# Two modulation chunks at the layer seam, a reordered log-decay block, and a shared expert spread between the gathers

## The edit

In layer 1 the chunk list begins with two ada chunks, in ring slots 1 and 3, loaded when the last gate and up products of these slots' experts are done; their products run before the first modulation, into PSUM banks 4 and 5, and are copied between the squares of x. The list of slots is written out per layer. On ScalarE the sigmoid of the convolution comes ahead of the log decays, and the log decays of both streams are done function by function; on VectorE the end of the log decays moves behind the tenth tap. TensorE waits for the small weights (small_in) one projection unit later, and the rows it transposes have a semaphore of their own (vec_in). The four loads of the modulation bias move from ScalarE's queue to SyncE's. The shared expert's second stream, ten products ahead of the first gather before, is now four products there, two between the gathers and four behind them; its transposes follow the first pass's gate and up products, in other PSUM banks. VectorE writes the third bfloat16 part directly, without ScalarE's cast.

```diff
-def chunk_list(ada_chunks):
-    chunks = [("in", I_CONV), ("in", I_NAX), ("ada", 0), ("in", I_QK), ("ada", 1), ("in", I_V), ("ada", 2), ("in", I_GG)]
-    return chunks + [("ada", m) for m in range(3, ada_chunks)] + [("out", half) for half in range(OUT_CHUNKS)] + [("shared", 0)]
-
-
-CHUNKS = [chunk_list(ada_chunks) for ada_chunks in ADA_MADE]
+ADA_SEAM = 2
+
+
+def chunk_list(layer):
+    if layer == 0:
+        chunks = [("in", I_CONV), ("in", I_NAX), ("ada", 0), ("in", I_QK), ("ada", 1), ("in", I_V), ("ada", 2), ("in", I_GG)]
+    else:
+        chunks = [("ada", m) for m in range(ADA_SEAM)] + [("in", c) for c in (I_CONV, I_NAX, I_QK, I_V)]
+        chunks += [("ada", 2), ("in", I_GG)]
+    return (chunks + [("ada", m) for m in range(3, ADA_MADE[layer])] + [("out", half) for half in range(OUT_CHUNKS)]
+            + [("shared", 0)])
+
+
+CHUNKS = [chunk_list(layer) for layer in range(DEPTH)]
 AT = [{chunk: n for n, chunk in enumerate(chunks)} for chunks in CHUNKS]
 PRE = [len(chunks) for chunks in CHUNKS]
+SEAM_SLOTS = (1, 3, 2, 0)
+CHUNK_SLOTS = [[n % PRE_SLOTS for n in range(PRE[0])]]
+CHUNK_SLOTS += [[SEAM_SLOTS[n] if n < len(SEAM_SLOTS) else (2, 0, 1)[(n - len(SEAM_SLOTS)) % PRE_SLOTS] for n in range(PRE[layer])]
+                for layer in range(1, DEPTH)]
+assert all(slots[-3:] == [2, 0, 1] or layer == 0 for layer, slots in enumerate(CHUNK_SLOTS))
 ADA_IN = 3
+TAPS_BEFORE_DECAYS = 10
...
-        return (n + current[0]) % PRE_SLOTS
+        return CHUNK_SLOTS[current[0]][n]
...
-    N_SMALL, N_VEC, N_ATTN = 22, 8, 2 * HEADS + 2
+    N_SMALL, N_VEC, N_ATTN = 16, 14, 2 * HEADS + 2
...
-                if layer:
-                    experts_done(4)
-                dma_in(sp, bias_rows, A["b_ada"][layer, 0:4 * P * ADA_FIRST].rearrange("(r n) -> r n", n=P), s["norm_in"])
-                for i, name in enumerate(("norm_mix", "norm_ffn")):
-                    dma_in(sp, gains[KT * i:KT * (i + 1), :], A[name][layer].rearrange("(k n) -> k n", k=KT), s["norm_in"])
 
                 for n in range(PRE[layer]):
-                    if n < PRE_SLOTS and layer == 0:
+                    if n == (ADA_SEAM if layer else 0):
+                        if layer:
+                            experts_done(4)
+                        dma_in(sp, bias_rows, A["b_ada"][layer, 0:4 * P * ADA_FIRST].rearrange("(r n) -> r n", n=P), s["norm_in"])
+                        for i, name in enumerate(("norm_mix", "norm_ffn")):
+                            dma_in(sp, gains[KT * i:KT * (i + 1), :], A[name][layer].rearrange("(k n) -> k n", k=KT), s["norm_in"])
+                    earlier = [m for m in range(n) if pre_slot(m) == pre_slot(n)]
+                    if earlier:
+                        chunk_used(sp, earlier[-1])
+                    elif layer == 0:
                         sp.wait_ge(s["first_done"], pre_slot(n) + 1)
-                    elif n < PRE_SLOTS:
+                    elif CHUNKS[layer][n][0] == "ada":
+                        gate_up_done(sp, pre_slot(n))
+                    else:
                         experts_done(pre_slot(n))
                         if pre_slot(n) == 0:
                             sp.wait_ge(s["x_done"], len(QUARTERS) * layer)
-                    if n >= PRE_SLOTS:
-                        chunk_used(sp, n - PRE_SLOTS)
                     slot = ring[:, pre_slot(n), :]
...
                     else:
+                        sp.wait_ge(s["ada_kept"], past("ada_kept") + ADA_LATER)
+                        load_bias(sp, layer, ADA_FIRST, ADA_CHUNKS, s["bias_in"])
                         load_gate_up(sp, pre_slot(n), [A[w][layer] for w in ("sh_w_gate", "sh_w_up")], s["shared_in"],
                                      "(k p) n -> p k n")
                         load_down(sp, pre_slot(n), A["sh_w_down"][layer], s["shared_in"])
...
-                    if n == 1:
+                    if CHUNKS[layer][n] == ("in", I_NAX):
                         sp.wait_ge(s["const_set"], len(CONSTANTS))
 
                         for r0, r1, name in ((R_DW, R_DWB, "conv_dw"),):
-                            dma_in(sp, vec[r0:r1, :], A[name][layer], s["small_in"])
+                            dma_in(sp, vec[r0:r1, :], A[name][layer], s["vec_in"])
...
                         if layer:
                             experts_done(3)
+                            chunk_used(sp, AT[layer]["ada", 1])
...
 
                     if not earlier_in_slot(k) and expert_slot(k) == 4:
-                        sp.wait_ge(s["sh_gu"], past("sh_gu") + STREAMS)
+                        sp.wait_ge(s["sh_low"], past("sh_low") + 1)
...
         def ada_bank(m):
+            if current[0] and m < ADA_SEAM:
+                return bank(4 + m, 0, P)
             return bank(0 if m < ADA_IN else 5 if m == ADA_IN else 3, 0, P)
...
-                    if m == 0:
+                    if m == (ADA_SEAM if current[0] else 0):
                         pe.wait_ge(s["la_ready"], past("la_ready") + STREAMS)
-                    elif m != ADA_IN:
+                    elif m != ADA_IN and not (current[0] and m < ADA_SEAM):
                         pe.wait_ge(s["ada_kept"], past("ada_kept") + m)
...
                 else:
+                    for m in range(ADA_SEAM):
+                        ada_step(m)
                     modulation(0, 6)
-                    for st in range(STREAMS):
-                        turn_x(0, st)
+                    turn_x(0, 0)
+                    pe.wait_ge(s["ada_kept"], past("ada_kept") + ADA_SEAM)
+                    turn_x(0, 1)
...
-                pe.wait_ge(s["small_in"], past("small_in") + 16 * N_SMALL)
                 pe.wait_ge(s["vec_in"], past("vec_in") + 16 * N_VEC)
...
                 project(I_CONV, slice(4, 5))
                 pe.wait_ge(s["proj_kept"], past("proj_kept") + 1)
+                pe.wait_ge(s["small_in"], past("small_in") + 16 * N_SMALL)
                 for st2 in range(STREAMS):
                     mm(bank(st2), lrT[:, P * st2:P * (st2 + 1)], wg[:], start=True, stop=True).then_inc(s["z_shown"], 1)
                 project(I_NAX)
-                ada_step(0)
+                if layer == 0:
+                    ada_step(0)
                 project(I_QK)
-                ada_step(1)
+                if layer == 0:
+                    ada_step(1)
 
...
-                shared_gate_up(1, range(3, KT)).then_inc(s["sh_gu"], 1)
+                shared_gate_up(1, range(3, 4)).then_inc(s["sh_low"], 1)
+                shared_gate_up(1, range(4, 5))
...
                 gather(6, G[0], 0).then_inc(s["X_shown"], 1)
-                for st in range(STREAMS):
-                    pe.wait_ge(s["sh_act"], past("sh_act") + st + 1)
-                    a_in = acts[:, st, :].rearrange("t (p j) -> t j p", j=2)
-                    for j in range(2):
-                        last = nc.tensor.transpose(bank(4 + st, P * j, P * (j + 1)), a_in[:, j, :], ident[:])
-                    last.then_inc(s["sh_turned"], 1)
+                shared_gate_up(1, range(5, 6))
                 pe.wait_ge(s["X_kept"], past("X_kept") + 1)
                 gather(6, G[0], 1).then_inc(s["X_shown"], 1)
+                shared_gate_up(1, range(6, KT)).then_inc(s["sh_gu"], 1)
+                pe.wait_ge(s["sh_act"], past("sh_act") + 1)
+
+                def turn_shared():
+                    for st in range(STREAMS):
+                        pe.wait_ge(s["sh_act"], past("sh_act") + st + 1)
+                        a_in = acts[:, st, :].rearrange("t (p j) -> t j p", j=2)
+                        for j in range(2):
+                            last = nc.tensor.transpose(bank(SHARED_BANKS[st], P * j, P * (j + 1)), a_in[:, j, :], ident[:])
+                        last.then_inc(s["sh_turned"], 1)
...
-                pe.wait_ge(s["sh_kept"], past("sh_kept") + STREAMS)
...
                     if p == 0:
+                        turn_shared()
+                        pe.wait_ge(s["sh_kept"], past("sh_kept") + STREAMS)
                         shared_down()
                     else:
...
                 for u, (st, half) in enumerate(QUARTERS):
                     if layer:
...
                     at = 2 * st + half
                     nc.scalar.activation(hTf[:, 512 * u:512 * (u + 1)], x[:, st, 512 * half:512 * (half + 1)], ACT.Square,
                                          accum_out=half_ss[:, at:at + 1]).then_inc(s["square_done"], 1)
-
-                def keep_ada(m):
-                    act.wait_ge(s["ada_done"], past("ada_done") + m + 1)
-                    nc.scalar.copy(ada[:, (ADA_FIRST + m) % ADA_CHUNKS, :], ada_bank(m)).then_inc(s["ada_kept"], 1)
+                    if layer and u % 2:
+                        keep_ada(u // 2)
...
+                act.wait_ge(s["proj_kept"], past("proj_kept") + 5)
+                nc.scalar.activation(csig, ci[:, 2:4, :], ACT.Sigmoid).then_inc(s["conv_sig"], 1)
+                z = [la[:, st2, :, :].rearrange("p a n -> p (a n)") for st2 in range(STREAMS)]
```

(100 more changed lines are left out.)

## What the kernel has to compute

```python
def ada_mod(cvec, w_ada, b_ada):
    m = jax.nn.silu(cvec) @ w_ada + b_ada
    return jnp.split(m[..., None, :], 6, axis=-1)

def trunk_layer(x, cvec, lw, gla_s0, k_ctx, v_ctx):
    sh1, sc1, g1, sh2, sc2, g2 = ada_mod(cvec, lw['w_ada'], lw['b_ada'])
    h = rms_norm(x, lw['norm_mix']) * (1 + sc1) + sh1
    gq, gk, gv, gg, glr, conv_in, nq, nk, nv = jnp.split(h @ lw['w_in'], split_points, axis=-1)
    gla_o, gla_state = gla_mixer(gq, gk, gv, gg, glr, ...)      # log_a = log_sigmoid(lr @ w_gk + b_gk) / 16
    conv_o = conv_module(conv_in, ...)                          # a * sigmoid(b), then 31 taps along the tokens
    ...                                                         # neighbourhood attention
    x = x + g1 * (jnp.concatenate([gla_o, conv_o, na], axis=-1) @ lw['w_out'])
    h = rms_norm(x, lw['norm_ffn']) * (1 + sc2) + sh2
    return x + g2 * moe(h, ...)          # 64 experts, top 8 of them, and one shared expert of width 256
```

## Where the time went without the edit

| | |
|---|---|
| median of three runs | 1424.39 us (1424.26 to 1427.96) |
| the profiled execution | 1424.85 us |
| its span | 1423.0 us |
| TensorE busy, weight loads | 1327.8 us (93%), 697.4 us |
| VectorE, ScalarE, GpSimd busy | 555.9, 381.5, 122.3 us |
| DMA | 501.48 MB, 352 GB/s on average |

### One profiled run, no edit

One profiled execution on the slowest core, in us unless ns is written; L12 is line 12 of the kernel. 1 busy time (PEld: TensorE's weight loads), 2 busy tenths in 40 slices (PEclk: granted clock), 3 DMA queues, 4 the chain that ended last, 5 costly groups with the idle time before them and its releaser, 6 DMA issues.

```text
span 1423.0 us, 28709 instructions
## 1 busy us (share of the span) xinstructions
PE 1327.8 (93%) x11906; PEld 697.4 (49%) x11957; DVE 555.9 (39%) x1387; ACT 381.5 (27%) x695; POOL 122.3 (9%) x323
## 2 busy tenths in 40 slices
PE   5999999999999998998889999999999989899996
PEld 4675866444444443443356666644444434344342
DVE  3291656233333232332235638343333333323322
ACT  1414214222222222222123231332222222222221
POOL 7370600000000000000000024000000000000000
PEclk8999999999999999999989999999999999999998
DMA  9765995899999999999955775859999999999994
GB/s 350 260 214 200 385 345 236 322 394 420 421 420 420 420 420 421 420 420 420 375 204 176 269 259 192 329 215 364 422 420 421 420 420 420 421 420 421 420 420 179
DMA packets 110755, 501.48 MB, mean 352 GB/s; under 512 B 14992, under 2 KB 21020, under 8 KB 60956
## 3 DMA queue, kind: packets, MB, share of 16 engines
q1 hardware_dynamic: 110108, 498.49, 87.7%
q0 software_dynamic: 384, 1.05, 0.2%
q10 hardware_dynamic: 128, 0.03, 0.0%
HBM read 496.29 MB, written 3.24 MB: 351 GB/s over the span
## 4 chain that ended last, share of the span: by engine, by line
PE 72%; DMA 16%; SPq 4%; DVE 3%; ACT 2%; issue 2%; POOL 0%; ACTq 0%; DVEq 0%
PE ps L1136 22%; PE ps L1155 9%; DMA ring<-in_exp_w_up 8%; DMA extra<-in_exp_w_up 7%; PE ps L1114 7%; PE ps L1162 6%; PE ps L823 5%; PE ps L1006 4%; SPq L419 3%; PE ps L820 3%; PE ps L393 3%; PE ps L937 1%; PE ps L1069 1%; PE ps L765 1%; DMA ring<-in_w_ada 1%
## 5 line engine op out<-in xcount | busy, mean ns | idle before, releaser
L1136 PE MATMUL ps<-ring,h 128*32 128x512 f32 x2112 | 366.2, 612 | 26.2 <-DMA ring<-in_exp_w_up 16.7
L1155 PE MATMUL ps<-ring,work 128*32 128x512 f32 x1056 | 191.2, 598 | 1.7 <-ACT work L1552 1.7
L1136 PEld LDWEIGHTS ps<-ring,h 128*32 128x32 f32 x2112 | 101.6, 113 | 184.2 <-issue 184.2
L1136 PE MATMUL ps<-store,h 128*32 128x512 f32 x512 | 154.6, 622 | 12.6 <-DMA extra<-in_exp_w_up 12.6
L1114 PEld LDWEIGHTS ps<-tm,work 128*128 128x128 bf16 x2496 | 144.4, 98 | 44.3 <-issue 43.1
L1136 PE MATMUL ps<-extra,h 128*32 128x512 f32 x704 | 159.1, 599 | 2.0 <-issue 2.0
L1114 PE MATMUL ps<-tm,work 128*128 128x128 bf16 x2496 | 156.9, 219 | 0.3 <-ACT h L1528 0.3
L1948 DVE TENSOR_TENSOR work<-work,ps 128x256 f32<-128x256 f32 x52 | 21.9, 421 | 263.8 <-ACT work L1545 263.8
L1162 PE MATMUL ps<-s,hot 128*128 128x512 bf16 x350 | 108.2, 379 | 7.8 <-issue 7.7
L1954 DVE TENSOR_SCALAR store<-ps,sm 128x512 f32<-128x512 f32 x100 | 74.8, 748 | 103.0 <-PE ps L1155 103.0
L1557 ACT CAST s<-store 128x512 bf16<-128x512 f32 x100 | 61.8, 618 | 178.9 <-DVE store L1954 178.9
(11 more groups left out here) (319 smaller groups left out, 1602.8 us busy)
## 6 DMA issues: line engine op xcount, KB each, us to landing
ring<-in_exp_w_gate SPq DMA_DIRECT2D x86, 1024.0 KB, 21.6
ring<-in_exp_w_up SPq DMA_DIRECT2D x86, 1024.0 KB, 24.9
ring<-in_exp_w_down SPq DMA_DIRECT2D x86, 1024.0 KB, 25.4
ring<-in_w_ada SPq DMA_DIRECT2D x24, 2048.0 KB, 11.5
extra<-in_exp_w_gate SPq DMA_DIRECT2D x22, 1024.0 KB, 22.3
extra<-in_exp_w_up SPq DMA_DIRECT2D x22, 1024.0 KB, 25.1
cat<-in_exp_w_down SPq DMA_DIRECT2D x22, 1024.0 KB, 25.2
store<-in_exp_w_gate SPq DMA_DIRECT2D x20, 1024.0 KB, 19.6
```

Of the source, the lines that this page charges most:

```text
L1136: last = mm(ps[first:first + TILE, 4, :], X_e[:, b, kt, first:first + TILE], gate_up(slot, kt), start=(kt == 0), stop=(kt == KT - 1))
L1155: last = mm(ps[first:first + TILE, y_bank, :], turn[:, P * j + first:P * j + first + TILE], down(slot, j, half), start=(j == 0), stop=(j = ...
```

## Timing with the edit

The kernel now needs 0.55% less time.

The changed kernel took 1418.95 us, median of six runs (1414.14 to 1419.86), against 1425.74 us for the kernel before (six runs): a ratio of 0.9945, 95% interval 0.9932 to 0.9957. That is 6.8 us less by the medians and 7.8 us by the ratio. The predicted time was 1417 us.

A forecast was written before the change was run, and what follows sets the result against it. TensorE was taken to bound layer 1's mixer, and loads to pace the expert stage. 3.8 + 1.5 + 1.5 + 1.0 - 0.5 = 7.3 us gave 1417 us, between 1411.5 and 1422 us 8 times in 10.

The forecast's parts named there:

- Two modulation products leave the mixer: Layer 1's mixer, bound by TensorE: two ada products of 1.89 us each move into the seam, saving 3.8 us.
- The taps must come earlier too: Layer 1's mixer: the 3.8 us holds only if the taps, with the sigmoid first, start about 9 us earlier.
- The seam was taken as free: Seam before layer 1: the two ada products go where TensorE waits 3.9 us ahead of the first transposes.
- small loads that might land late: Layer 1's small loads, issued behind a chunk waiting for the last of x, come about 5 us later; 0.5 us charged.
- the unlikely case against: Early chunks hold last expert passes, small loads land late, seam products delay squares: near 1430 us; slower given 0.06.
- Bias loads off ScalarE: Layer 1's gated linear attention: bias loads delayed an exponential, then GpSimd and TensorE; 1.5 of 2.2 us waits back.
- Small weights waited for later: Start of layer 0: waiting for the small weights one unit later saves TensorE about 1.5 us.
- Shared expert spread: Expert stages: six of ten shared expert products, about 2.7 us, move behind the first gather; 0.5 us gained per layer.
- The other side: Two early chunks, 4 MB, hold last expert passes some 5 us each way; with seam delays, near 1430 us; slower given 0.06.

## Review

### Why the prediction came near, and where its terms were off

The changed kernel took 6.8 us less by the medians, 7.8 us by the ratio; 7.3 us had been forecast. The main cause is the stretch from the first projection product of layer 1 to its V projection. TensorE hardly pauses there (0.2 us before, nothing after), two modulation products were taken out of it, and it took 57.70 us before and 53.14 and 53.15 us after. With the two modulation products put back alone it took 57.25 us, and the kernel came to 0.9974 of the time before instead of 0.9945. The seam takes 0.4 to 1.65 us of these 4.55 us back. The next largest part, 2.1 to 3.4 us in layer 0, has a shown cause only for 0.8 to 1.3 us.

- **Two modulation products leave the mixer: 3.8 us forecast.** Right in mechanism and size: 4.1 us come back when they return. The last 0.4 us of the 4.55 fits the log-decay block of ScalarE, which has two table loads of 1.28 us fewer and no longer leaves a gap (0.2 us) ahead of the third product group; it was not measured alone.
- **The taps must come earlier too.** Right. They started 9.3 us earlier behind the first projection product (20.5 us for 29.8), where about 9 us had been forecast. With the sigmoid put back behind the log decays TensorE waited 1.7 us for the last tap and the stretch took 55.5 us. The Trainium skill, "ScalarE activation tables: per-element evaluation and per-set limits", section "What a function is on this engine", puts two functions of different sets one table load of 1283 ns apart; the trace agrees, with 1.28 us for each of them.
- **The seam was taken as free; this is the step that failed.** The two modulation products were to fill the 3.9 us for which TensorE stands idle there; only 0.5 us was charged, for small loads that might land late, and a delay of the squares was named only in the unlikely case against. The loads did not hold TensorE. But the 3.9 us could not be used: TensorE begins its next product 3.7 to 4.5 us after the last sum in all eight traces, with and without the modulation products, and the trace shows no semaphore in that time (the kernel reads a count and branches there; that this is what takes the time was not tried). What could be filled was the pause behind it, 1.84 us for the norm of x, and the two products took 3.85 us or more. Also, the copy of the first modulation product stands in ScalarE's order between the squares, waits 4.62 us for TensorE, and holds the third square although its input was ready; the norm starts about 3 us later. So the transposes of x start 17.7 and 19.0 us after the start of the last down products, where it was 14.5 us before and with the products put back. Part of the loss came back in a way that the prediction did not have: behind the modulation products the transposes of x ran at the full clock, 3.84 us, where they took 6.7 us before. Net, the seam lost 0.4 to 1.65 us against before and 0.9 to 2.1 us against the run with the products put back. With the copies moved behind the squares the norm was in time again, the seam took 20.48 us, and the kernel 1415.47 us, 0.9935 of the time before.
- **Bias loads off ScalarE: 1.5 us forecast, 0.5 us measured** (82.83 to 82.34 us from the V to the output projection). The mechanism was there, the size was not. The loads held ScalarE's exponential for only about 0.5 us: the products that it reads ended at 860.91 us, the loads at 861.33 us. The rest of GpSimd's idle time of 2.66 us was not theirs, and 2.13 us of it stay, for TensorE's pair products; TensorE still waits 2.0 us for GpSimd in that attention, for 2.5 us before. No run put the loads back alone.
- **Small weights waited for later: 1.5 us forecast.** The wait was 1.3 us before, 0.8 us with it put back alone, and is gone in the changed kernel. Layer 0 up to its output projection is 2.1 to 3.4 us shorter. The rest of that begins before the first changed wait: one product at the start took 3.5 us in the one trace of before and 1.95 us in all seven others. With a single trace of before, whether that belongs to the change stays open.
- **Shared expert spread: 1.0 us forecast, nothing measured.** In the changed kernel's profile the first expert pass starts 1.2 us earlier after the output projection (68.25 us, not 69.46), and the second pass at the same distance as before (90.50 and 90.54 us): what moved behind the first pass takes it back. In layer 0 that distance was 90.5 us before and 90.7 and 91.8 us after. The term should have been zero; no run undid this part alone.
- **The other side did not come.** The early chunks did not hold the last expert weights: the last load that the final pass of layer 0 waits for took 25.99 us to land, 25.97 us before, and the chunks were issued behind it. The Trainium skill, "DMA: Bandwidth & Descriptors", section "Two DMAs through the same engine are not ordered", says that the descriptors of one queue of one DMA engine start in order, by which chunks issued last start last; these two numbers are in accord with that.

So the sum came near because its largest term was right, and by luck in the others, whose errors cancel: two were too large (1.5 for 0.5, and 1.0 for nothing), the seam's loss was 0.4 to 1.65 us for 0.5, layer 0 gave 2.1 to 3.4 us for 1.5, and the mixer 4.55 us for 3.8. Added up, the measured terms give 5.5 to 8 us.

### What to carry to other kernels

Moving work out of a stretch where an engine never pauses shortens that stretch by the work's own length, if the next thing that could bind, here the taps, is moved as well. What it costs where it goes has to be priced too: of a pause there, count only the part that waits for something named, since the part with no semaphore stayed here and the work ran behind it. Follow the moved work's result too: its copy, put into the order of an engine that does the critical steps there, waits for the producer in front of them, so place it behind the last of them. And before counting on a removed pause, look at which engine is busy right behind it.

### What the runs showed that was not expected

- The granted clock of the transposes in the seam goes with what TensorE did just before, but that is not all. From 731 to 740 us, a stretch that begins with the transposes of x, it was 0.64 before, so that of its two levels, 1.2 and 2.4 GHz, the lower held for most of it, and the transposes took 6.7 us behind an idle TensorE; with products ahead of them they took 3.6 to 3.8 us in each of six traces. But those products ran at either level themselves: behind the same sums and idle times of 3.84 and 3.78 us, the two modulation products took 3.85 us in one execution of the changed kernel (granted clock 1.00 from 720 to 740 us) and 5.00 us in another (0.70 from 728 to 733 us). What decides between the two is not shown. The seam's loss of 0.4 us belongs to the first execution, that of 1.65 us to the second.
- Two executions of the same kernel differed by 7.3 us of span (1412.4 and 1419.7 us) at mean clocks of 0.986 and 0.976, more than any of the terms argued about here. Beside the changed kernel's second timing, five executions at 0.976 to 0.984, stood twelve of the kernel before at 0.975 to 0.981; how much of the whole gain is clock was not tried. Distances between the same products inside one stage repeated to 0.02 us where TensorE had kept the full clock.
